# Moving weight splits and a row's spread in a decoder layer's second half

**Trace summary.** One profiled execution on the slowest core, in us unless ns is written; L12 is line 12 of the kernel. 1 busy time (PEld: TensorE's weight loads), 2 busy tenths in 40 slices (PEclk: granted clock), 3 DMA queues, 4 the chain that ended last, 5 costly groups with the idle time before them and its releaser, 6 DMA issues.

```text
span 400.2 us, 4525 instructions; the slowest of 8 cores (395.6 to 400.2 us)
## 1 busy us (share of the span) xinstructions
PE 364.1 (91%) x1658; PEld 285.5 (71%) x1658; DVE 321.9 (80%) x507; ACT 201.5 (50%) x312; POOL 7.0 (2%) x16
## 2 busy tenths in 40 slices
PE   3336999999999999999999999999899999989993
PEld 1315478888888888888888888855577888768871
DVE  0547884795659978878899999997699999989967
ACT  2114374444346334453615538277388777677440
POOL 0000000000000000000000030000000000010000
PEclk9986999999999999999999999999999999999997
DMA  7999999889999899998989998998999999989701
GB/s 200 327 298 355 298 342 337 321 283 331 328 339 346 286 317 341 328 321 299 312 297 309 332 308 300 331 316 303 311 345 319 314 329 345 335 285 296 265 0 52
DMA packets 14119, 120.06 MB, mean 300 GB/s; under 512 B 1489, under 2 KB 2513, under 8 KB 6034
## 3 DMA queue, kind: packets, MB, share of 16 engines
q1 hardware_dynamic: 13634, 118.33, 89.2%
q0 software_dynamic: 464, 1.45, 1.4%
HBM read 119.25 MB, written 0.52 MB: 299 GB/s over the span
## 4 chain that ended last, share of the span: by engine, by line
PE 75%; DVE 10%; DMA 10%; ACT 2%; issue 1%; SPq 1%; POOL 0%; DVEq 0%; ACTq 0%
PE ps L461 14%; PE ps L463 14%; PE ps L462 14%; PE ps L500 8%; PE ps L502 7%; PE ps L501 7%; DMA raw<-up 7%; DMA w_raw<-down 3%; PE ps L636 3%; DVE low L355 3%; DVE piece L966 2%; PE ps L487 2%; DVE w_lo L944 1%; PE ps L644 1%; PE ps L659 1%
## 5 line engine op out<-in xcount | busy, mean ns | idle before, releaser
L461 PE MATMUL ps<-high,u_hi 128*128 128x512 f32 (+1 forms) x296 | 119.3, 403 | 11.9 <-DVE low L355 10.3
L355 DVE TENSOR_TENSOR low<-raw,high 128x1024 fp32r<-128x1024 f32 (+1 forms) x100 | 115.3, 1198 | 10.7 <-ACT high L739 10.4
L463 PE MATMUL ps<-high,u_lo 128*128 128x512 f32 (+1 forms) x296 | 115.5, 390 | 0.0
L462 PE MATMUL ps<-low,u_hi 128*128 128x512 f32 (+1 forms) x296 | 115.2, 389 | 0.0
L739 ACT ACTIVATE high<-raw 128x1024 fp32r<-128x1024 f32 (+1 forms) x100 | 97.6, 1035 | 4.2 <-DMA raw<-up 4.0
L966 DVE SCALAR_TENSOR_TENSOR piece<-piece,c_row 128x1024 f32<-128x1024 f32 x72 | 84.9, 1220 | 15.5 <-DMA piece<-ada 15.5
L461 PEld LDWEIGHTS ps<-high,u_hi 128*128 128x128 f32 x296 | 56.0, 189 | 26.2 <-DVE low L355 11.3
L463 PEld LDWEIGHTS ps<-high,u_lo 128*128 128x128 f32 x296 | 55.9, 189 | 12.2
L462 PEld LDWEIGHTS ps<-low,u_hi 128*128 128x128 f32 x296 | 56.2, 190 | 10.5
L500 PE MATMUL ps<-w_hi,gt_hi 128*128 128x512 f32 (+1 forms) x154 | 56.4, 366 | 2.4 <-DVE gt_lo L953 2.4
L944 DVE TENSOR_TENSOR w_lo<-w_raw,w_hi 128x1024 fp32r<-128x1024 f32 x40 | 47.1, 1220 | 11.5 <-ACT w_hi L749 11.5
(11 more groups left out here) (119 smaller groups left out, 248.3 us busy)
## 6 DMA issues: line engine op xcount, KB each, us to landing
raw<-up SPq DMA_DIRECT2D x22, 2048.0 KB, 16.0
piece<-ada SPq DMA_DIRECT2D x17, 2048.0 KB, 15.1
w_raw<-down SPq DMA_DIRECT2D x20, 1024.0 KB, 9.3
raw<-w_in SPq DMA_DIRECT2D x2, 2048.0 KB, 17.3
raw<-w_out SPq DMA_DIRECT2D x2, 2048.0 KB, 14.3
piece<-ada SPq DMA_DIRECT2D x4, 512.0 KB, 32.5
piece<-down SPq DMA_DIRECT2D x2, 1024.0 KB, 13.5
h<-x_rows SPq DMA_DIRECT2D x2, 512.0 KB, 11.9
```

What stands on the lines that cost most here:

```text
L355: eng.tensor_tensor(low[s][:, k, 0:n], raw[s][:, k, 0:n], high[w % HIGH][:, k, 0:n].bitcast(f32), ALU.subtract).then_inc(low_ok, 1)
L461: pe.matmul(out, x_h, high[hs][:, k, 0:n], start=(k == 0), stop=False)
L462: pe.matmul(out, x_h, low[ls][:, k, 0:n], start=False, stop=False)
L463: mm = pe.matmul(out, x_l, high[hs][:, k, 0:n], start=False, stop=(k == last))
```

**Starting point.**

| what | value |
|---|---|
| median of 3 runs | 401.2 us (400.93 to 401.75) |
| the profiled execution | 402.14 us, span 400.2 us |
| PE busy | 364.1 us (91%) |
| DVE busy | 321.9 us (80%) |
| ACT busy | 201.5 us (50%) |
| DMA | 120.06 MB, mean 300 GB/s |
| spans of the 8 cores | 395.6 to 400.2 us |

**Reference program.**

```python
u = modulate(h, sh1, sc1)
h = layer_norm(ALPHA * h + 0.5 * (1 + gt1) * swiglu(u, ffn1_w1, ffn1_w3, ffn1_w2), ln1_g, ln1_b)
u = modulate(h, sh2, sc2)
z = u @ w_in + b_in                         # q, k, v, p
a = sliding_window_attention(rope(q), rope(k), v, sinks)   # window 128, 8 heads, 2 of k and v
m = multiscale_pool(p, w_pool, pool_scale)
y = concatenate([a, m]) @ w_out + b_out
h = layer_norm(ALPHA * h + (1 + gt2) * y, ln2_g, ln2_b)
u = modulate(h, sh3, sc3)
h = layer_norm(ALPHA * h + 0.5 * (1 + gt3) * swiglu(u, ffn2_w1, ffn2_w3, ffn2_w2), ln3_g, ln3_b)
# swiglu(u, w1, w3, w2) = (silu(u @ w1) * (u @ w3)) @ w2;  sh, sc, gt = c_act @ w_ada + b_ada
# D_MODEL = SEQ = 1024, D_FF = 2816, float32
```

**Modification.** On ScalarE and VectorE, quarters of G0 and G1 are split earlier: G0's first quarter ahead of the first attended store and of the second mask, the others around it, half of G1's low parts ahead of the third norm. `values` waits for the own block's mask before its first matmul and for the previous block's mask before its second, where it waited for both. In the last block, w2's split (`w2_high`, `w2_low`) stands ahead of the silu and the gating product. On TensorE, the spread of g3's row stands behind the last down product.

```diff
             def values(kv):
                 rows = slice(kv * HEAD, (kv + 1) * HEAD)
-                pe.wait_ge(pt_ok, 2 * kv + 2)
                 for tile in (OWN, PREV):
+                    pe.wait_ge(pt_ok, 2 * kv + (1 if tile == OWN else 2))
...
             gated_transposes(E2 + BLOCKS - 1)
-            pe.wait_ge(last_in, 32)
-            spread_row(g3_row, UP)
             for half in range(2):
                 spread(2, half, (1, TR + 1)[half])
             down(E2 + BLOCKS - 1)
 
+            pe.wait_ge(last_in, 32)
+            spread_row(g3_row, UP)
             pe.wait_ge(gate_ok, 6)
             spread_row(b3_row, TR)
...
             load_table(ACT.Silu)
+            high_part(G0, 0, 1)
             attended(0)
             gate_store(1, 0, 3)
             gate_store(1, 1, 0)
-            high_part(G0, 0, 1)
+            high_part(G0, 1, 2)
             attended(1)
-            high_part(G0, 1, 4)
+            high_part(G0, 2, 4)
             high_part(G0 + 1, 0, 4)
...
+                if i == BLOCKS - 1:
+                    for j in range(2):
+                        w2_high(BLOCKS + i, j)
                 silu(e)
                 if i + 2 < BLOCKS:
                     high_part(G0 + i + 2, 0, 2)
-                for j in range(2):
-                    w2_high(BLOCKS + i, j)
+                if i < BLOCKS - 1:
+                    for j in range(2):
+                        w2_high(BLOCKS + i, j)
...
             probabilities(1)
+            low_part(dve, G0, 0, 1)
+            masked(1)
             more("B", 4)
-            masked(1)
             more("B", 5)
+            low_part(dve, G0, 1, 2)
             more("B", 6)
             coefs(2)
-            low_part(dve, G0, 0, 4)
+            low_part(dve, G0, 2, 4)
+            low_part(dve, G0 + 1, 0, 2)
             norm_stats(2)
             normalise(2)
...
-            low_part(dve, G0 + 1, 0, 4)
+            low_part(dve, G0 + 1, 2, 4)
             more("B", 7)
...
+                if i == BLOCKS - 1:
+                    w2_low(BLOCKS + i, 0, 2)
                 gate_product(e)
                 if i + 2 < BLOCKS:
                     low_part(dve, G0 + i + 2, 0, 2)
-                w2_low(BLOCKS + i, 0, 2)
+                if i < BLOCKS - 1:
+                    w2_low(BLOCKS + i, 0, 2)
```

**Predicted.** The prediction took TensorE (364.1 of 400.2 us busy) as the bound, beside a nearly full DMA stream. Its terms, 0.4 + 0.2 + 1.2 = 1.8 us off 401.2, gave 399.4 us, range 398.2 to 400.9.

**After the run.** Change in run time: -0.3%.

| what | before | after |
|---|---|---|
| median of 22 runs each | 401.9 us | 401.12 us |
| ratio after to before | | 0.997 (0.9956 to 0.9984) |
| the profiled execution | 402.14 us, span 400.2 us | 400.1 us, span 398.1 us |
| PE busy | 364.1 us | 365.4 us |

The ratio is worth 1.2 us of 401.9 (0.6 to 1.8), and the forecast was 1.8. Both medians take in every run, and 2 of the 22 before and 4 of the 22 after fell in a slower state of the chip; the ratio compares the rest, whose medians are 401.8 and 401.0 us. The kernel before itself measured 401.9 us in the 22 runs that stood beside the change, 0.7 us more than the three runs that the forecast started from.

The account below looks back on a forecast made before the run.

Parts of the forecast that it names:

- Step one: Second value product: starting with the first mask removes TensorE's 0.51 us wait, about 0.1 us comes back, net 0.4 us.
- the feared way to slower: G0 lands only just before its split, the second value product starts some 2.9 us late, time near 402.7 us; slower 0.08.
- Step two: Start of the second feed-forward: 2.27 us of VectorE work leaves, TensorE waits only 0.17 us there; worth 0.2 us.
- Step three: Tail: earlier w2 split and g3's row behind the last down product let that product start sooner, 1.2 us gained.
- Step four: Second feed-forward: the later wait of some 1.8 us, behind a w2 load taking 12.68 us, moves along and stays.

**Why the prediction was wrong: a base that was low, and an end that the clock cut short.**

**What the change saved, and where.** The kernel is faster because TensorE no longer stands still for both masks before the second value product, and because its last down product starts sooner. In the traces at the full clock the change removes 0.58 us at the second value product (3.90 to 3.32 us after the first, on all eight cores), 0.28 us from there to block 1 of the second feed-forward, and 0.8 us from block 9's transposes to the end on the slowest core, 1.66 us in all; measured were 1.2 us (0.6 to 1.8). With only the head of the change (value product and earlier splits of G0 and G1) the kernel took 0.9962 and 0.9983 of the time before in two trials, with only its end 0.9969 and 0.998, each uncertain by 0.12 to 0.19%: about half the gain lies in each.

**The time itself missed its range.** The forecast was 399.4 us (398.2 to 400.9), reckoned down from a median of three runs, 401.2 us. Over 22 runs the kernel before has a median of 401.9 and the change 401.12. The 0.7 us of the base alone carries 399.4 to 400.1, and the range to 401.6, which would hold 401.12; the other 1 us is the gain, 0.8 us between these medians (1.2 by the ratio) where 1.8 was forecast. So the first step that failed is the starting point of the sum: three runs, spread over 400.93 to 401.75, stood for a kernel whose median over more runs is 401.9.

**Step one, the second value product: right, a little small.** The forecast took 0.5 us of wait away and gave 0.1 back for the split quarter ahead of the mask, 0.4 net. It was 0.58: the quarter's low part ended just as the mask could start, so nothing came back, and TensorE lost its pause as a whole. G0's landing, the feared way to slower, was no matter: ScalarE split the quarter at 269.61 us without a wait.

**Step two, the start of the second feed-forward: right.** 0.2 us forecast, 0.28 measured. VectorE was relieved of 2.27 us there and TensorE gained only what it had waited, 0.17 us, and a little more.

**Step three, the end: the term that was mis-sized.** 1.2 us were forecast, and the last down product did start 1.26 us sooner after the last matmul of the one before it (2.04 us against 3.30). But the forecast went on that the two rows behind it (g3's and b3's, spread by four matmuls each) take 2 x 1.98 us and "end as VectorE needs them", and put nothing in the sum for a wait there. Where TensorE's full clock held that was so: on cores 0 to 3 all eight matmuls were done in 3.69 to 3.83 us (on core 1 it fell late in the eighth), VectorE waited no longer than the 0.14 us of before, and the whole 1.24 us reached the end. On the slowest core they took 4.33 us, as the granted clock fell from 2.4 to 1.2 GHz while the last two ran (0.79 and 1.05 us instead of 0.59); VectorE waited 0.57 us for b3's row, and 0.8 us of the gain were left. The clock fell at another moment on each core, and so the loss was 0 to 0.5 us; with the end of the change alone it was 0 to 0.4 us in one trial and up to 0.9 us in the other, on other cores. That a row moved behind the last dense product can meet the lower clock is what the forecast left out.

**Step four, the waits for w2 loads in the second feed-forward "move along and stay": half right.** They stay, and loads make such waits: the chains that ended last name w2 loads of 11 to 13 us behind them, and with 0.5 MB more to load per block, at a granted clock of 0.81, at which no core had waited in other runs, they came back at 0.3 to 4.6 us per core. But they do not stay on one place or one core. Before, the eight blocks from block 1's transposes to block 9's took 68.26 to 70.99 us by core, after, 68.34 to 71.40, and their mean rose from 69.28 to 69.80. That 0.52 us is as large as the 0.46 us by which the measured gain is under the trace's sum, which is the picture of a head start paid back in waiting for loads that come no sooner. It is one profile of each, though; on the slowest cores the stretch shrank by 0.17 us, and the cores of the second profile were 0.56 us earlier on the mean already before the first place that the change touches. A trial with extra loads, so that they bind, gave 1.0074 for the kernel before, 1.0085 with the head alone and 1.0062 with the whole change, each uncertain by 0.3 to 0.4%, while in its traces the blocks were not longer (82.3, 81.4 and 81.7 us). With seven w2 loads of both kernels cut to half, at a clock where nobody waited for one, the change was worth 1.8 us of 430, but only to some 0.9 us. So how much is given back at the full clock stays open, and since 1.66 lies inside 0.6 to 1.8 it may be nothing.

The Trainium skill, "Trainium Architecture — The Big Picture", section "The hierarchy (trn2)", says that neighbouring cores (0 and 1, 2 and 3, and so on) share one HBM stack; the spans of the changed kernel fit that, though no run here shows the sharing itself: in each such pair one ended 2.3 to 3.8 us after the other (396.7 and 394.4 us, 394.7 and 397.8, 394.0 and 397.8, 398.1 and 394.6), and the later one is the one with the longer eight blocks. The Trainium skill, "DMA: Bandwidth & Descriptors", section "Specifications", gives about 358 GB/s as the limit of HBM for a core; a block's 3.15 MB in 8.53 us would need 369 GB/s. The trace agrees in so far as no core of the changed kernel passed 350 GB/s in a window of 20 us from 290 us on; in the 10 us slices of its pages the slowest core reached 354 there, and core 1 reached 369 from 276 to 286 us, so a short stretch can pass that figure.

**What to carry to other kernels.**

When work is moved behind the last big product, follow it to the last instruction that reads it: what leaves one engine's critical stretch may be waited for at the end by another, and here about 0.45 us of 1.26 were lost so on the slowest core. Look at the granted clock there too: behind the last dense product it fell to the lower level, at 392.0 us on the slowest core, before the moved work was done at 393.4. A split of weights may be moved ahead of a mask or a norm at no cost where the engine's idle time in the timeline is longer than the split, and it is worth only the wait of the engine that is the bottleneck. Where several cores stall in turn on loads, read that stretch on all of them and not on the slowest, and take the base of a forecast with the spread of its runs.

**What the runs showed of the hardware beyond expectation.**

With the same loads, TensorE's granted clock changed whether a core waited for them: at 1.00 (2.4 GHz) a block took 8.53 us and five of eight cores waited for w2 loads in the changed kernel; at 0.81, between its two levels, it took 9.75 us, and in the profiles of the head alone and of the end alone no core waited. The kernel before went from 401.9 to 430 us on that chip.

Eight matmuls with one row of weights behind the last down product took 3.69 to 3.70 us where the clock held at 2.4 GHz, and 4.33 us on the slowest core, where it fell to 1.2 GHz at 392.0 us; from 389.03 us to the fall TensorE had run these matmuls alone, without a pause. Cores 0 to 3 lost nothing by it, the slowest about 0.45 us.
